# Eight-core hybrid decoder layer: values as the standing operand in the attention, memory keys spread over the heads, gate statistics earlier

**Profiler page.** The page is one execution under the profiler, slowest core; times in us unless marked ns, Lnnn a source line. Parts: engine busy times, 40 slices in busy tenths (PEclk is TensorE's granted clock), DMA queues, the critical chain, the costliest instruction groups (busy, mean ns, idle before and its releaser), DMA issues.

```text
span 336.3 us, 4616 instructions; the slowest of 8 cores (333.7 to 336.3 us)
## 1 busy us (share of the span) xinstructions
PE 325.6 (97%) x1786; PEld 280.5 (83%) x1786; DVE 259.9 (77%) x304; ACT 236.1 (70%) x335; POOL 34.9 (10%) x39
## 2 busy tenths in 40 slices
PE   6999999999999999999999999999999999999992
PEld 6888888888888889999989988997778888887882
DVE  1774406997666997999888798879869997868794
ACT  3677744866768948585745697687889967768762
POOL 1000020000000532454110010000230000000000
PEclk9999999999999999999999999999999999999998
DMA  7999918205659360490659979977999999999931
GB/s 180 317 305 346 333 31 240 95 33 196 180 191 282 100 242 0 158 272 17 244 198 295 259 257 281 316 262 261 256 310 283 319 340 337 334 339 333 340 122 63
DMA packets 12549, 77.91 MB, mean 232 GB/s; under 512 B 1520, under 2 KB 1648, under 8 KB 4208
## 3 DMA queue, kind: packets, MB, share of 16 engines
q1 hardware_dynamic: 12240, 77.40, 71.7%
q10 hardware_dynamic: 288, 0.22, 0.2%
HBM read 77.09 MB, written 0.52 MB: 231 GB/s over the span
## 4 chain that ended last, share of the span: by engine, by line
PE 75%; DVE 12%; DMA 6%; ACT 3%; POOL 1%; issue 1%; POOLq 0%; ACTq 0%
PE ps L1229 20%; PE ps L1231 20%; PE ps L1230 20%; DMA w_raw<-weights 5%; DVE w_lo L386 4%; PE ps L1235 4%; DVE one_minus_beta L988 3%; PE ps L1365 3%; PE ps L1269 3%; PE ps L1272 2%; PE ps L1275 2%; DVE memT_lo L344 2%; DMA gains_and_bias<-small 1%; ACT w_hi L338 1%; POOL row_stats L540 1%
## 5 line engine op out<-in xcount | busy, mean ns | idle before, releaser
L386 DVE TENSOR_TENSOR w_lo<-w_raw,w_hi 128x1024 fp32r<-128x1024 f32 (+1 forms) x78 | 114.0, 1495 | 26.9 <-ACT w_hi L338 26.9
L338 ACT ACTIVATE w_hi<-w_raw 128x1024 fp32r<-128x1024 f32 (+1 forms) x78 | 94.6, 1257 | 17.0 <-DMA w_raw<-weights 16.9
L1229 PE MATMUL ps<-w_hi,h_T 128*128 128x512 f32 x80 | 32.1, 402 | 0.0
L1229 PE MATMUL ps<-w_hi,xT_hi 128*128 128x512 f32 x80 | 31.5, 394 | 0.0
L1231 PE MATMUL ps<-w_hi,h_T 128*128 128x512 f32 x80 | 31.3, 391 | 0.0
L1231 PE MATMUL ps<-w_hi,xT_lo 128*128 128x512 f32 x80 | 31.2, 390 | 0.0
L1230 PE MATMUL ps<-w_lo,h_T 128*128 128x512 f32 x80 | 31.2, 390 | 0.0
L1230 PE MATMUL ps<-w_lo,xT_hi 128*128 128x512 f32 x80 | 31.2, 390 | 0.0
L1229 PE MATMUL ps<-w_hi,ff_hidden_T 128*128 128x512 f32 (+1 forms) x68 | 25.8, 379 | 0.3 <-DVE w_lo L386 0.3
L1231 PE MATMUL ps<-w_hi,ff_hidden_T 128*128 128x512 f32 (+1 forms) x68 | 25.6, 377 | 0.0
L1230 PE MATMUL ps<-w_lo,ff_hidden_T 128*128 128x512 f32 (+1 forms) x68 | 25.6, 377 | 0.0
(11 more groups left out here) (221 smaller groups left out, 761.8 us busy)
## 6 DMA issues: line engine op xcount, KB each, us to landing
w_raw<-weights SPq DMA_DIRECT2D x47, 1024.0 KB, 8.9
w_ahead<-weights SPq DMA_DIRECT2D x10, 1024.0 KB, 9.6
x_rows<-x_rows SPq DMA_DIRECT2D x4, 1024.0 KB, 20.1
x_and_key_weights<-first SPq DMA_DIRECT2D x7, 512.0 KB, 10.6
x_later<-x_later SPq DMA_DIRECT2D x4, 512.0 KB, 16.3
w_raw_A<-weights SPq DMA_DIRECT2D x1, 1024.0 KB, 5.0
w_raw_B<-weights SPq DMA_DIRECT2D x1, 1024.0 KB, 9.9
memT<-mem_t SPq DMA_DIRECT2D x1, 1024.0 KB, 10.4
```

The source lines that it names most:

```text
L338: return nc.scalar.activation(out, src, ACT.Copy)
L386: dve.tensor_tensor(piece(W_LO, u, j), raw_piece(u, j), f32(piece(W_HI, u, j)), ALU.subtract).then_inc(w_lo, 1)
L1229: mm(out, s_hi, m_hi, start=first, stop=False)
```

**Starting point.**

| | before |
|---|---|
| median of 3 runs | 337.81 us |
| the profiled execution: time, span of its slowest core | 338.26 us, 336.3 us |
| TensorE busy | 325.6 us (97%), 1786 matmuls |
| VectorE busy | 259.9 us (77%) |
| ScalarE busy | 236.1 us (70%) |
| GpSimd busy | 34.9 us (10%) |
| mean DMA rate, bytes | 232 GB/s, 77.91 MB |
| chain that ended last | PE 75%, DVE 12%, DMA 6%, ACT 3%, POOL 1% |

**Task.**

```python
xn = rms_norm(x, norm_mix_g)
proj = xn @ w_in                              # u, gv, q, k, v
u, gv = gelu(u), gelu(gv)
mixed = einsum(tril(w_spatial), rms_norm(gv, per group of 128)) + b_spatial
a_out = head_rms(u * mixed)                   # 4 groups of 128
A[t,s] = sigmoid(z[t,s]) * prod over s<j<t of (1 - sigmoid(z[t,j]))   # 8 heads of 64, strictly causal
b_out = head_rms(A @ v)
h = x + (concat(a_out, b_out) * head_norm_g) @ w_out
h = h + cross_attention(rms_norm(h), rms_norm(mem))    # 4 heads, 256 memory tokens
h = h + relu(rms_norm(h) @ w_ff1)**2 @ w_ff2
y = rms_norm(h, norm_final_g)
```

**Modification.**

- In `attend` the values stand in TensorE and the weights `A_T`, both parts at once, move: 8 matmuls of 256 columns for a head where there were 16 of 128. The product comes out turned, 128 rows (64 of the upper, 64 of the lower values) by 2 parts by 128 tokens.
- ScalarE copies it to `XO`, and a new `fold` on TensorE (two f32 matmuls against `PAIR`, two identities of 64 one above the other) sums the four parts and turns them back. ScalarE copies four heads at once to `O`; VectorE's `join_values` goes.
- Memory keys are made one eighth per head after heads 0 to 2 and 4 to 6, half of the last one after head 7, half behind it; the whole spatial mix comes after head 3. ScalarE and VectorE split them two eighths at a time.
- The products of beta for heads 0 and 1 move from GpSimd to VectorE.
- The squares of gated u are summed ahead of the scan of head 7, and their rstd is made ahead of GpSimd's product for head 7; u is turned after head 6, before the memory keys there. The row of the memory's rstd is turned after head 7, where it was turned after head 0.

The diff, without new names, new places, and the renumbered waits of the later stages:

```diff
-MEM_BANK = (3, 3, 3, 3, 4, 6, 7, 6) + (3, 2, 3, 2, 3, 6, 3, 3)
+MEM_BANK = (3, 3, 3, 3, 3, 3, 6, 6) + (3, 2, 3, 2, 3, 6, 3, 3)
+def mem_count(n):
+    return n // 2 + 1 if n < KC else KC // 2 + n - KC + 1
...
-    return max((m + 1 for m in range(n) if MEM_BANK[m] == MEM_BANK[n]), default=KC)
+    return max((mem_count(m) for m in range(KC, n) if MEM_BANK[m] == MEM_BANK[n]), default=mem_count(KC - 1))
...
                                pattern=[[0, GROUPS], [-1, P]], channel_multiplier=1).then_inc(wsp_masked, 1)
-            for h in range(HEADS):
+            rstd(RGV, SGV, P, gv_summed, 1)
+            rstd(RSM, SSM, D, m_summed, MB)
+            pool.wait_ge(weighed, 2)
+            for h in range(2, HEADS):
+                if h == HEADS - 1:
+                    rstd(RA, SA, P, a_summed, 1)
                 weigh(h)
-                if h == 0:
-                    rstd(RSM, SSM, D, m_summed, MB)
-                if h == 1:
-                    rstd(RGV, SGV, P, gv_summed, 1)
             rstd(RO[:, 0:4], SO[:, 0:4], HD, o_summed, 1)
-            rstd(RA, SA, P, a_summed, 1)
             rstd(RO[:, 4:8], SO[:, 4:8], HD, o_summed, 2)
...
+            def head_parts(h):
+                act.wait_ge(pv_done, h + 1)
+                if h == 0:
+                    act.wait_ge(gv_gained, 1)
+                elif h >= 2:
+                    act.wait_ge(folded, h - 1)
+                nc.scalar.activation(XO[h % 2][:, :, :], blocks(PS[:, 2, quarts[0]]), ACT.Copy).then_inc(xo_done, 1)
+            def copy_heads(half):
+                act.wait_ge(folded, 4 * half + 4)
+                nc.scalar.activation(O[:, quarts[half]], PS[:, 2, quarts[1]], ACT.Copy).then_inc(o_done, 1)
             def mem_keys_hi(f):
-                act.wait_ge(kv2_done, f + 1)
-                split_hi(K2T[:, 0, f, :], PS[:, MEM_BANK[f], quarts[0]]).then_inc(kv2_hi, 1)
+                act.wait_ge(kv2_done, f + 2)
+                split_hi(K2T[:, 0, f:f + 2, :], blocks(PS[:, MEM_BANK[f], :], N_MEM)).then_inc(kv2_hi, 1)
...
+            values_hi(7)
+            act.wait_ge(wt_turned, 1)
+            split_hi(WT[:, 0, :, :], blocks(PS[:, 1, :])).then_inc(wt_hi, 1)
+            nc.scalar.activation(SQG[:, :], GV[:, :], ACT.Square).then_inc(gv_sq, 1)
             act.wait_ge(mem_rows_in, 16)
...
                 nc.scalar.activation(MEM_ROWS[:, b, :], MEM_ROWS[:, b, :], ACT.Square, accum_out=SSM[:, b:b + 1]).then_inc(m_summed, 1)
-            values_hi(7)
-            act.wait_ge(wt_turned, 1)
-            split_hi(WT[:, 0, :, :], blocks(PS[:, 1, :])).then_inc(wt_hi, 1)
-
-            nc.scalar.activation(SQG[:, :], GV[:, :], ACT.Square).then_inc(gv_sq, 1)
...
                     for k in range(4):
-                        last = split_hi(GATED_T[:, 0, k, :], PS[:, 3, tok(k)], gain(G_HEAD, k))
+                        last = split_hi(GATED_T[:, 0, k, :], PS[:, 5, tok(k)], gain(G_HEAD, k))
                 else:
...
             for h in range(HEADS):
-                if h < 4:
-                    mem_keys_hi(h)
+                if h in (1, 3, 6):
+                    mem_keys_hi(h - 1 if h < 6 else 4)
                 a_hi(h)
-                if h == 6:
+                if h >= 1:
+                    head_parts(h - 1)
+                if h == 5:
                     act.wait_ge(gated, GROUPS)
                     nc.scalar.activation(SQG[:, :], U[:, :], ACT.Square).then_inc(a_sq, 1)
-                if h >= 6:
-                    mem_keys_hi(h - 2)
+                if h == 4:
+                    weights_hi(act, U_K2 + 3)
                 if h + 2 < HEADS:
                     one_minus_betas(h + 2)
+                    if h == 4:
+                        copy_heads(0)
                     betas(h + 2)
-                if h == 4:
-                    weights_hi(act, U_K2 + 3)
                 if h == 0:
...
                     weight_hi(act, U_OUT_A + 1, 0)
-                    mem_keys_hi(6)
                     merged_hi(1)
                     weight_hi(act, U_OUT_A + 1, 1)
-            mem_keys_hi(7)
+            mem_keys_hi(6)
+            head_parts(7)
+            copy_heads(1)
             act.wait_ge(o_done, 2)
...
-            def join_values(half):
-
-                dve.wait_ge(pv_done, 4 * half + 4)
-                nc.vector.tensor_reduce(O[:, quarts[half]].rearrange("p (h d) -> p h d", d=HD),
-                                        PS[:, 2, :].rearrange("p (h a d) -> p h d a", a=2, d=HD), AX.X, ALU.add).then_inc(o_done, 1)
-
             def mem_keys_lo(f):
-                dve.wait_ge(kv2_hi, f + 1)
-                split_lo(K2T[:, 1, f, :], PS[:, MEM_BANK[f], quarts[0]], K2T[:, 0, f, :]).then_inc(kv2_lo, 1)
+                dve.wait_ge(kv2_hi, mem_count(f))
+                split_lo(K2T[:, 1, f:f + 2, :], blocks(PS[:, MEM_BANK[f], :], N_MEM), K2T[:, 0, f:f + 2, :]).then_inc(kv2_lo, 1)
...
                 split_lo(MEM_LO[:, k, :], MEM_RAW[:, k, :], MEM_HI[:, k, :], gain(G_MEM, k)).then_inc(m_lo, 1)
+            def first_weigh(h):
+                dve.wait_ge(scanned, h + 1)
+                dve.wait_ge(sig, 2 * h + 2)
+                nc.vector.tensor_tensor(BETA[h][:, 0:SEQ - 1], BETA[h][:, 0:SEQ - 1], M[h][:, 1:SEQ], ALU.mult).then_inc(weighed, 1)
+            first_weigh(0)
             values_lo(7)
...
             split_lo(WT[:, 1, :, :], blocks(PS[:, 1, :]), WT[:, 0, :, :]).then_inc(wt_lo, 1)
+            first_weigh(1)
             group_sum(SGV, SQG[:, :], GROUPS, gv_sq, 1, gv_summed)
...
             dve.wait_ge(gv_gained, 1)
-            dve.wait_ge(rstd_made, RSTD_MEM)
-            nc.vector.tensor_copy(MEM_WIDE[:, :, :], wide(RSM, P)).then_inc(wide_made, 1)
...
                     for k in range(4):
-                        last = split_lo(GATED_T[:, 1, k, :], PS[:, 3, tok(k)], GATED_T[:, 0, k, :], gain(G_HEAD, k))
+                        last = split_lo(GATED_T[:, 1, k, :], PS[:, 5, tok(k)], GATED_T[:, 0, k, :], gain(G_HEAD, k))
                 else:
...
                 h, mb = divmod(i, MB)
-                dve.wait_ge(kv2_hi, KC + i + 1)
+                dve.wait_ge(kv2_hi, mem_count(KC + i))
                 split_lo(V2[:, 1, mb, tok(h, QUART)], PS[:, MEM_BANK[KC + i], quarts[0]], V2[:, 0, mb, tok(h, QUART)], RSM[:, mb:mb + 1]).then_inc(kv2_lo, 1)
             for h in range(HEADS):
-                if h < 4:
-                    mem_keys_lo(h)
+                if h == 4:
+                    for g in range(GROUPS):
+                        dve.wait_ge(mix_done, GROUPS)
+                        nc.vector.scalar_tensor_tensor(U[:, tok(g)], PS[:, 3, tok(g)], SMALL[:, 5 * KC + g:5 * KC + g + 1], U[:, tok(g)],
+                                                       ALU.add, ALU.mult).then_inc(gated, 1)
+                if h in (1, 3, 6):
+                    mem_keys_lo(h - 1 if h < 6 else 4)
                 a_lo(h)
-                if h == 4:
-                    join_values(0)
-                if h == 6:
-                    group_sum(SA, SQG[:, :], GROUPS, a_sq, 1, a_summed)
-                if h >= 6:
-                    mem_keys_lo(h - 2)
                 if h == 1:
...
                     weight_lo(dve, U_K2 + 2, h - 1)
-                if h == 0:
-                    dve.wait_ge(wide_turned, 3)
-                    nc.vector.tensor_copy(RM[:, :], PS[:, 2, quarts[0]]).then_inc(rows_copied, 1)
-                if h + 2 < HEADS:
-                    scan(h + 2)
                 if h == 4:
...
                 if h == 5:
-                    for g in range(GROUPS):
-
-                        dve.wait_ge(mix_done, GROUPS)
-                        nc.vector.scalar_tensor_tensor(U[:, tok(g)], PS[:, 3, tok(g)], SMALL[:, 5 * KC + g:5 * KC + g + 1], U[:, tok(g)],
-                                                       ALU.add, ALU.mult).then_inc(gated, 1)
+                    group_sum(SA, SQG[:, :], GROUPS, a_sq, 1, a_summed)
+                if h + 2 < HEADS:
+                    scan(h + 2)
+                if h == 5:
+                    group_scale(U[:, :], RA, GROUPS, RSTD_A, a_scaled)
                     group_sum(SO[:, 0:4], SQO[:, quarts[0]], 4, o_sq, 1, o_summed)
...
                     group_scale(O[:, quarts[0]], RO[:, 0:4], 4, RSTD_O0, o_scaled)
-                    group_scale(U[:, :], RA, GROUPS, RSTD_A, a_scaled)
+                    nc.vector.tensor_copy(MEM_WIDE[:, :, :], wide(RSM, P)).then_inc(wide_made, 1)
                     weight_lo(dve, U_V2[0], 0)
...
                     merged_lo(0)
+                    dve.wait_ge(wide_turned, 3)
+                    nc.vector.tensor_copy(RM[:, :], PS[:, 3, quarts[0]]).then_inc(rows_copied, 1)
                     weight_lo(dve, U_OUT_A, 0)
-                    mem_keys_lo(6)
                     merged_lo(1)
...
             weight_lo(dve, U_OUT_A + 1, 0)
-            mem_keys_lo(7)
-            join_values(1)
+            mem_keys_lo(6)
             weight_lo(dve, U_OUT_A + 1, 1)
...
                 pe.wait_ge(at_lo, 2 * h + 2)
```

(94 more changed lines are left out.)

**After the run.** Change in run time: -0.39%.

The changed kernel takes 336.67 us where the kernel before took 337.94 us (medians of nine runs each), a ratio of 0.9961 with a 95% interval of 0.9948 to 0.9974: 1.3 us faster. The runs of either kernel above 350 us are disturbed ones, and the ratio leaves them out.

What follows compares the result with a forecast made beforehand. TensorE was taken to set the attention's pace, with VectorE close behind. Minus 6.2, plus 2.9, plus 1.2, minus 0.5 gave about minus 2.6 us, a little lost to VectorE: 335.6 us, range 332.9 to 338.4.

Steps and rivals of the forecast that it cites:

- The matmuls with values cost by number and not by columns; 0.78 us are saved per head.: Attention, product with the values: 16 matmuls in 1.74 us become eight in 0.96 us, saving 6.2 us over eight heads.
- The fold adds 0.22 to 0.5 us per head.: Attention, TensorE: two new plain f32 fold matmuls per head, estimated from the transposes, add 1.8 to 4 us.
- VectorE lets it.: Attention: VectorE, busy 46.67 of 50.40 us with under 4 us to spare, lets TensorE's saving count, a little lost.
- The product for head 0 on VectorE stands on the path and costs 1.2 us or more.: Before the first turn of the weights: VectorE's added product over 1,023 columns delays that turn; plus 1.2 us.
- Spread memory keys and earlier statistics of u close most of the 0.8 us in which TensorE idles, minus 0.5 us.: Attention: both reorderings remove most of TensorE's 0.8 us of idle time, counted as minus 0.5 us.
- The gain of the attention reaches the end.: After the attention: the last weight-transfer wait belongs to a stream gated by places TensorE frees, so the gain should survive.

**Why the prediction was right in direction and forecast too large a gain.**

The measured 336.67 us lies within the predicted range (332.9 to 338.4 us), on the slower side of the forecast 335.6 us: 1.3 us were gained where 2.2 us were forecast. Main cause of the missing gain: gated u is turned after head 6, one head sooner, ahead of memory keys that don't need it, and the chain that makes it ready was not sooner by as much. TensorE stands idle for 2.4 us on every core, and near the end of that the clock of five cores falls to 1.2 GHz, which costs 1.5 us more on four of them, the slowest core among these, and 2.9 us on the fifth. With the turn alone put back behind head 7 the kernel took 0.9863 of the time before, against 0.9961 with it: 3.3 us, known to about 1 us. So the rest of the change is worth 1.4% (4.6 us), and the early turn takes most of it back. That the total still lay in the range is in part luck, as two steps missed in opposite directions.

- *The matmuls with values cost by number and not by columns; 0.78 us are saved per head.* Right: 16 of 128 columns took 1.82 us from start to the next work, 8 of 256 columns 1.03 us.
- *The fold adds 0.22 to 0.5 us per head.* Right: 0.36 us for two f32 matmuls of 64 columns, which the profile counts as four. Net 0.43 us a head, 3.4 us for eight.
- *VectorE lets it.* Right for six heads, not for two. With the values moving again, both kernels turning u late, the kernel was 2.1 us slower, not 3.4 us: between heads 4 and 5, and between heads 6 and 7, the saved time turned into waits for VectorE.
- *The product for head 0 on VectorE stands on the path and costs 1.2 us or more.* Wrong, with the wrong sign. The sum added the product's own time and left out what it freed. The eight lower parts of the memory in front of it took 6.99 us beside GpSimd's products and 3.50 us without them, and TensorE's first turn of the weights came 1.0 to 1.2 us sooner on seven of eight cores. With the two products put back on GpSimd the kernel was 1.5 us slower.
- *Spread memory keys and earlier statistics of u close most of the 0.8 us in which TensorE idles, minus 0.5 us.* This is the step that failed most. None of the 0.8 us was at the turn of gated u: in the kernel before it followed without idle time, and 0.55 us of the idle time was a wait for lower parts of key weights. The statistics were made sooner, but right beside the last scan and GpSimd's last product: the rstd (GpSimd's operation on the four sums) took 2.96 us instead of 1.01 us and the scaling 2.48 us instead of 0.69 us. The sum took the turn as ready when it came up in TensorE's order. It should have followed the chain: squares at 150.5 us, sum, rstd, scaling, and TensorE free at 155.4 us. Even with the old durations it was close; with the overlap it ended at 157.7 us.
- *The gain of the attention reaches the end.* Right in the main: with the turn of gated u put back, 3.1 us less in the attention on the slowest core gave 3.3 us by the ratios of the times, and 2.1 us between the spans of the two profiled executions, as the part behind the attention took up to 1.5 us longer there.

The cause of the slow scaling is shown by one edit. With GpSimd's last product held back until gated u is scaled, the same scaling took 0.69 us, TensorE waited 0.60 us instead of 2.4 us, no core's clock fell, and the kernel took 0.9870 of the time before. The Trainium skill, page "SBUF — State Buffer", section "Who interferes with whom", says that a VectorE instruction with two inputs in SBUF contends with a GpSimd instruction that reads SBUF, that the port pair which they share is an exclusive lock, and that the order of issue decides who blocks. By that rule, the traces agree: the scaling started 0.06 us after a product of 1.99 us and took 2.48 us, its own 0.69 us and nearly the whole product. That the rstd took 2.96 us beside the scan may have the same cause; no run tried it.

The sum by the runs, from the start of the logits of head 2 to the start of the last product with the values, on the slowest core: 59.2 us before. The kernel with moving values and the late turn took 56.8 us, so everything else in the change brought 2.4 us, of which the sooner first turn is 1.0 to 1.2 us. The standing values brought 1.4 us more (55.4 us), and 0.8 us in the last product, which lies behind this stretch. The early turn of gated u cost 3.1 us: 58.5 us were measured in the changed kernel.

That the wait brings the fall of the clock rests on two kinds of run. In the two kernels that shorten or remove the wait the clock stayed up on all eight cores between 153 and 161 us. In the kernel with the first two products back on GpSimd, where the wait of 2.4 us was still there, it fell on four of eight cores. Why some cores keep the clock stays open. What spreading the memory keys brings alone was not measured either. It is a part of the 2.5 us (ratio 0.9925) that the kernel without standing values and without the early turn gained. Of these the first two products are about 1.5 us, by the run that put them back on GpSimd.

**What to carry to other kernels.**

When an operation of a saturated engine is moved ahead of other work, work out when its input is ready from the chain that makes it, with the durations that the operations have beside their new neighbours; moving one turn of four matmuls ahead of work that did not need it cost 3.3 us here, a wait of 2.4 us and a fall of the clock. When VectorE reads two operands from SBUF, look at what GpSimd does at the same time: moving two GpSimd products to VectorE was worth 1.5 us here, and making GpSimd wait for one VectorE operation 3.1 us. Joining matmuls of 128 moving columns into half as many of 256 was worth 2.1 us for eight heads, even at the price of two small ones per head.

**What the runs showed of the hardware that was not expected.**

- An operation of GpSimd on 128x4 numbers took 2.96 us beside a scan of 2.29 us on VectorE, against 1.01 us alone.
- A matmul of 128 moving columns takes 0.114 us from TensorE here (1.82 us for 16), one of 256 columns 0.12 to 0.13 us, one of 64 columns in f32 0.09 us for each of the two that the profile counts.
- The same wait of 2.4 us was followed by a fall of the clock on five cores and not on three, in one execution of the same program; the fall lasted 3.4 us on four cores and 6.8 us on the fifth. After an idle time of 0.60 us no core's clock fell.
- A VectorE operation of 0.47 us on 128x256 numbers that started during a GpSimd product took 2.2 us.
